# Experts: the scatter as an exact one-hot product of split sums, and another order around the last scatter

**Trace summary.** The page is one execution under the profiler, slowest core; times in us unless marked ns, Lnnn a source line. Parts: engine busy times, 40 slices in busy tenths (PEclk is TensorE's granted clock), DMA queues, the critical chain, the costliest instruction groups (busy, mean ns, idle before and its releaser), DMA issues.

```text
span 2794.7 us, 44754 instructions
## 1 busy us (share of the span) xinstructions
PE 2705.3 (97%) x19124; PEld 2305.5 (82%) x19124; DVE 2115.3 (76%) x2117; ACT 1628.4 (58%) x1637; POOL 146.3 (5%) x152
## 2 busy tenths in 40 slices
PE   8999999999999999999999999999899999988999
PEld 7977898887788787887878787778778988877997
DVE  6677654657788889898989898877666867766685
ACT  4554443455467677676767677746545645554563
POOL 1000000000000000000000000000520000051000
PEclk9999999999999999999999999999999999999999
DMA  6344554544478989898988999953214455312442
GB/s 220 136 167 170 185 186 161 183 151 149 157 273 343 345 345 343 339 349 328 357 331 340 343 357 348 355 185 115 77 61 162 182 188 179 107 63 85 167 181 106
DMA packets 90510, 616.16 MB, mean 220 GB/s; under 512 B 10704, under 2 KB 10960, under 8 KB 20656
## 3 DMA queue, kind: packets, MB, share of 16 engines
q1 hardware_dynamic: 85392, 598.61, 57.4%
q0 software_dynamic: 4896, 14.36, 2.1%
HBM read 611.88 MB, written 1.05 MB: 219 GB/s over the span
## 4 chain that ended last, share of the span: by engine, by line
PE 83%; DVE 10%; ACT 4%; issue 2%; DMA 0%; SPq 0%; DVEq 0%; ACTq 0%
PE ps L700 24%; PE ps L701 23%; PE ps L702 23%; DVE wlo L1737 3%; ACT whi L1322 1%; PE ps L1005 1%; PE ps L1036 1%; PE ps L1182 1%; PE ps L1026 1%; ACT s L1622 1%; PE ps L1161 1%; PE ps L1193 1%; DVE s L2104 0%; PE ps L909 0%; ACT W L1726 0%
## 5 line engine op out<-in xcount | busy, mean ns | idle before, releaser
L1737 DVE TENSOR_TENSOR wlo<-raw,whi 128x2048 fp32r<-128x2048 f32 (+3 forms) x588 | 1306.8, 2228 | 412.4 <-ACT whi L1322 403.9
L1322 ACT ACTIVATE whi<-raw 128x2048 fp32r<-128x2048 f32 (+3 forms) x588 | 1092.5, 1859 | 400.9 <-PE ps L702 384.3
L700 PE MATMUL ps<-whi,xTh 128*128 128x512 f32 (+5 forms) x1464 | 573.6, 392 | 12.0 <-issue 5.1
L702 PE MATMUL ps<-whi,xTl 128*128 128x512 f32 (+5 forms) x1464 | 563.8, 385 | 0.0
L701 PE MATMUL ps<-wlo,xTh 128*128 128x512 f32 (+5 forms) x1464 | 563.6, 385 | 0.0
L701 PE MATMUL ps<-xTl,whi 128*128 128x256 f32 x1480 | 418.2, 283 | 0.0
L700 PE MATMUL ps<-xTh,whi 128*128 128x256 f32 x1480 | 417.3, 282 | 0.0
L702 PE MATMUL ps<-xTh,wlo 128*128 128x256 f32 x1480 | 417.3, 282 | 0.0
L700 PEld LDWEIGHTS ps<-whi,xTh 128*128 128x128 f32 x1464 | 278.4, 190 | 72.6 <-issue 11.3
L702 PEld LDWEIGHTS ps<-whi,xTl 128*128 128x128 f32 x1464 | 277.9, 190 | 58.0
L701 PEld LDWEIGHTS ps<-wlo,xTh 128*128 128x128 f32 x1464 | 278.5, 190 | 53.4
(11 more groups left out here) (561 smaller groups left out, 3484.2 us busy)
## 6 DMA issues: line engine op xcount, KB each, us to landing
raw<-in_units_dram SPq DMA_DIRECT2D x544, 1024.0 KB, 4.9
raw<-in_units_dram SPq DMA_DIRECT2D x18, 512.0 KB, 3.5
raw<-in_units_dram SPq DMA_DIRECT2D x6, 768.0 KB, 6.3
raw<-in_units_dram SPq DMA_DIRECT2D x8, 544.0 KB, 3.5
raw<-in_units_dram SPq DMA_DIRECT2D x6, 688.0 KB, 4.1
g<-in_b_gate_dram POOLq DMA_DIRECT2D x16, 256.0 KB, 9.0
raw<-in_units_dram SPq DMA_DIRECT2D x4, 576.0 KB, 4.6
mk<-in_c_dn_dram POOLq DMA_DIRECT2D x2, 576.0 KB, 10.3
```

Source lines behind the costliest of these rows:

```text
L700: self.e.matmul(out, ah, bh, start=start, stop=False)
L702: return self.e.matmul(out, al, bh, start=False, stop=stop)
L1322: self.e.activation(self.m.hi[u % NHL][:, 0:n], self.m.raw[u % NRAW][:, 0:n], ACT.Copy) \
L1737: self.e.tensor_tensor(self.m.lo[u % NHL][:, 0:n], self.m.raw[u % NRAW][:, 0:n], self.m.hi[u % NHL][:, 0:n].bitcast(F32), ALU.subtract) \
```

**Timings so far.**

- time, median of 3 runs: 2798.68 us (2796.76 to 2802.83)
- the profiled execution's own time: 2796.86 us
- its span in the trace: 2794.7 us, granted clock 0.993
- busy share: PE, DVE, ACT: 97%, 76%, 58%
- the eight experts, first gather to last scatter: about 790 to 1826 us of the span
- FP32R matmuls of 512 columns, starts in the trace: 917.00, 917.24, 917.47, 917.71, 917.94 us
- first gather: starts with the high and with the low rows: 790.1 and 792.0 us, 16 matmuls each

**Computes.**

```python
def _swiglu(x, w1, w3, w2):
    return (jax.nn.silu(x @ w1) * (x @ w3)) @ w2

def _moe(x, w_router, w1, w3, w2):
    ...
    logits = (xt @ w_router).astype(jnp.float32)
    top_v, top_e = lax.top_k(logits, TOP_K)
    gates = jax.nn.softmax(top_v, axis=-1)
    ...
    yb = lax.map(run, (buf.reshape(n_blocks, EXPERT_BLOCK, D), block_e)).reshape(P, D)
    y = jnp.zeros((T, D), x.dtype).at[stok].add(yb[dest] * sg[:, None].astype(x.dtype))
    return y.reshape(B, S, D)
```

**Patch.**

- `sel`, the one-hot matrix without gates, is turned (into `selT`, two buffers) and used for the scatter; `selg` is gone. The expert's output is split in a high part (ScalarE) and a low part (VectorE) that lie in `hTe`, and the scatter is two FP32R products. VectorE multiplies by the gate as it adds to y.
- The next gather, which stood before `across(ex, 6)`, is cut in halves of 512 rows: one after the last e2 unit and before the last scatter, the other after the opening of the next e1. `across(ex, 6)` follows the first e2 unit.
- The opening stands at the end of the branch of the expert before; the turn stands between the two units of the first e1. The first scatter stands three units earlier.

```diff
@@ -94,6 +94,10 @@
             self.second(t, hl, second)
+
+    def expert_sum(self, cb):
+
+        return [h[:, 4 * cb:4 * cb + 4, :].rearrange("p (t a) n -> p t (a n)", t=2) for h in self.hTe]
@@ -173,8 +177,8 @@
             self.xs, self.iota = hl("xs", [128, 2, 1024], c0), t("iota", [128, 256], I16, c0)
-            self.sel, self.selg = t("sel", [128, 2, 256], F32R, c0), t("selg", [128, 2, 256], F32, c0)
-            self.selgT = t("selgT", [128, 2, 256], F32, c0)
+            self.sel = t("sel", [128, 2, 256], F32R, c0)
+            self.selT = [t(f"selT{k}", [128, 2, 256], F32R, c0) for k in range(2)]
             with ExitStack() as c1:
@@ -377,7 +381,8 @@
             o += [("rows",)] + pr[0] + [("rank",)] + pr[1][0:1] + [("count",)] + pr[1][1:2] + [("route",)] + pr[2][0:1]
-            o += [("counts",)] + pr[2][1:2] + [("gather", 0)]
+            o += [("counts",)] + pr[2][1:2]
+            o += [("gather", 0, 0), ("open", 0), ("gather", 0, 4)]
             self.moe()
@@ -387,22 +392,23 @@
             o += [("gains",)] if ex == 7 else []
-            o += [("begin", ex), ("turn", ex)]
+            o += [("begin", ex)]
             for cb in range(7):
-                o += self.gemm(("e1", ex, cb), "moe", m.xT, W1, "m", 8, 512 * cb, 512, xg)
+                e1 = self.gemm(("e1", ex, cb), "moe", m.xT, W1, "m", 8, 512 * cb, 512, xg)
+                o += e1 if cb else e1[0:1] + [("turn", ex)] + e1[1:2]
                 if cb > 0:
...
                     o += [("select", ex + 1)]
-            if ex < 7:
-                o += [("gather", ex + 1), ("across", ex, 6)]
             e2 = [self.gemm(("e2", ex, cb), "moe", m.hTe, W2, "m", 28, 512 * cb, 512, [("hTe", ex, c) for c in range(7)])
                   for cb in range(2)]
-            n = 3 if ex == 7 else 7
-            if ex == 7:
-                o += e2[0][0:1] + [("across", 7, 6)]
-            o += e2[0][ex == 7:] + e2[1][0:n] + [("scatter", ex, 0)] + e2[1][n:] + [("scatter", ex, 1), ("finish", ex)]
+            o += e2[0][0:1] + [("across", ex, 6)] + e2[0][1:] + e2[1][0:2] + [("rest", ex, 0)] + e2[1][2:4]
+            o += [("scatter", ex, 0)] + e2[1][4:]
+            o += [("gather", ex + 1, 0)] if ex < 7 else []
+            o += [("scatter", ex, 1)]
+            o += [("open", ex + 1), ("gather", ex + 1, 4)] if ex < 7 else []
+            o += [("finish", ex)]
@@ -733,7 +743,7 @@
         (xh, xl), kt, last = G.x, G.kt, j == len(G.units) - 1
-        begun = j == 0 and g == self.opened
+        begun = j == 0 and g[0] == "e1" and g[2] == 0
         if j == 0 and not begun:
@@ -749,6 +759,9 @@
             for need in G.needs:
+                self.e.wait_ge(*self.at(*need))
+        if j == 1 and g[0] == "e1" and g[2] == 0:
+            for need in G.needs[1::2]:
                 self.e.wait_ge(*self.at(*need))
@@ -962,18 +975,11 @@
-    def expert(self, ex, j0, j1):
-
-        self.turn(ex)
-        self.opened = ("e1", ex, 0)
-        self.open_expert(self.opened)
-        super().expert(ex, j0, j1)
-
     def open_expert(self, g):
...
         self.open.add(self.p.slot[g])
-        for need in G.needs:
+        for need in G.needs[0::2]:
             self.e.wait_ge(*self.at(*need))
@@ -993,27 +999,26 @@
-    def gather(self, ex):
+    def gather(self, ex, d0):
         e, m = self.e, self.m
         e.wait_ge(*self.at("sel", ex))
-        for half in range(2):
-            for d0 in (0, 4):
-                key = ("xg", ex, half, d0)
-                ps = self.fill(key, key)
-                for d in range(4):
-                    for q in range(2):
-                        ins = e.matmul(ps[:, d * 256:d * 256 + 256],
-                                       m.xs[half][:, q, (d0 + d) * 128:(d0 + d + 1) * 128], m.sel[:, q, :],
-                                       start=(q == 0), stop=(q == 1))
-                ins.then_inc(*self.up("mm_moe", ("full",) + key))
+        for half in (1, 0):
+            key = ("xg", ex, half, d0)
+            ps = self.fill(key, key)
+            for d in range(4):
+                for q in range(2):
+                    ins = e.matmul(ps[:, d * 256:d * 256 + 256], m.xs[half][:, q, (d0 + d) * 128:(d0 + d + 1) * 128],
+                                   m.sel[:, q, :], start=(q == 0), stop=(q == 1))
+            ins.then_inc(*self.up("mm_moe", ("full",) + key))
...
         e, m = self.e, self.m
-        ps = self.fill(("turn", ex), ("selgT", ex))
+        e.wait_ge(*self.at("sel", ex))
+        ps = self.fill(("turn", ex), ("selT", ex))
         for s in range(2):
...
                 o = s * 256 + q * 128
-                ins = e.transpose(ps[:, o:o + 128], m.selg[:, q, s * 128:s * 128 + 128], m.ident[:, :])
+                ins = e.transpose(ps[:, o:o + 128], m.sel[:, q, s * 128:s * 128 + 128].bitcast(F32), m.ident[:, :])
         ins.then_inc(*self.up("turned_moe", ("full", "turn", ex)))
@@ -1028,13 +1033,18 @@
         e, m = self.e, self.m
-        ps = self.fill(("sc", ex, cb), ("y", ex, cb))
-        e.wait_ge(*self.at("selgT", ex))
+        ps, T = self.fill(("sc", ex, cb), ("y", ex, cb)), m.selT[ex % 2]
+        high, low = m.expert_sum(cb)
+        e.wait_ge(*self.at("selT", ex))
+        e.wait_ge(*self.at("hiT", "ev", "e2", ex, cb))
+        for q in range(2):
+            for s in range(self.tiles):
+                e.matmul(ps[:, q * 512:q * 512 + 512], T[:, s, q * 128:q * 128 + 128], high[:, s, :], start=(s == 0), stop=False)
         e.wait_ge(*self.at("ev", "e2", ex, cb))
...
             for s in range(self.tiles):
-                ins = e.matmul(ps[:, q * 512:q * 512 + 512], m.selgT[:, s, q * 128:q * 128 + 128], m.hb[:, cb, s, :],
-                               start=(s == 0), stop=(s == self.tiles - 1))
+                ins = e.matmul(ps[:, q * 512:q * 512 + 512], T[:, s, q * 128:q * 128 + 128], low[:, s, :], start=False,
+                               stop=(s == self.tiles - 1))
             ins.then_inc(*self.up("mm_moe", ("full", "sc", ex, cb, q), ("full", "sc", ex, cb)))
@@ -1415,21 +1425,25 @@
         elif what == "gather":
-            for d0 in (0, 4):
-                key = ("xg", a[0], 0, d0)
-                e.wait_ge(*self.at("full", *key))
-                e.activation(m.xT[0][:, d0:d0 + 4, :], bands(self.psum(*key), 4), ACT.Copy) \
-                    .then_inc(*self.up("a_moe", key))
+            ex, d0 = a
+            key = ("xg", ex, 0, d0)
+            e.wait_ge(*self.at("full", *key))
+            e.activation(m.xT[0][:, d0:d0 + 4, :], bands(self.psum(*key), 4), ACT.Copy).then_inc(*self.up("a_moe", key))
         elif what == "turn":
             e.wait_ge(*self.at("full", "turn", a[0]))
-            e.activation(m.selgT[:, :, :], bands(self.psum("turn", a[0]), 4)[:, 0:2, :], ACT.Copy) \
-                .then_inc(*self.up("a_moe", ("selgT", a[0])))
+            if a[0] > 1:
+                e.wait_ge(*self.at("full", "sc", a[0] - 2, 1))
+            e.activation(m.selT[a[0] % 2][:, :, :], bands(self.psum("turn", a[0]), 4)[:, 0:2, :], ACT.Copy) \
+                .then_inc(*self.up("a_moe", ("selT", a[0])))
         elif what == "across":
...
                 .then_inc(*self.up("a_moe", ("hiT", "hTe", ex, cb)))
+        elif what == "rest":
+            e.wait_ge(*self.at("unit", self.p.unit[("e2", a[0], 1), 0]))
+            self.expert_high(*a)
         elif what == "rms":
@@ -1533,12 +1547,12 @@
             elif ex:
-                e.wait_ge(*self.at("full", "sc", ex - 1, cb))
+                e.wait_ge(*self.at("full", "ac", ex - 1, 6 - cb))
             e.activation(m.hb[:, cb % 2, 0:self.tiles, :], bands(ps)[:, 0:self.tiles, :], ACT.Sigmoid) \
...
         elif nm == "e2":
-            e.activation(m.hb[:, g[2], 0:self.tiles, :], bands(ps)[:, 0:self.tiles, :], ACT.Copy) \
-                .then_inc(*self.up("a_moe", ("ev",) + g))
+            if g[2]:
+                self.expert_high(*g[1:])
         elif nm == "dc":
@@ -1719,6 +1733,12 @@
                     .then_inc(*self.up("a_delta", ("qdT",) + K))
+
+    def expert_high(self, ex, cb):
+        g, n = ("e2", ex, cb), self.tiles
+        self.e.wait_ge(*self.at("full", *g))
+        self.e.activation(self.m.expert_sum(cb)[0][:, 0:n, :], bands(self.psum(*g))[:, 0:n, :], ACT.Copy) \
+            .then_inc(*self.up("a_moe", ("hiT", "ev") + g))
@@ -1837,13 +1857,13 @@
         elif what == "gather":
-            if a[0] == 0:
+            ex, d0 = a
+            key = ("xg", ex, 1, d0)
+            if a == (0, 0):
                 self.gated(2)
-            for d0 in (0, 4):
-                key = ("xg", a[0], 1, d0)
-                e.wait_ge(*self.at("full", *key))
-                e.tensor_copy(m.xT[1][:, d0:d0 + 4, :], bands(self.psum(*key), 4)).then_inc(*self.up("d_moe", key))
-            if a[0] == 0:
+            e.wait_ge(*self.at("full", *key))
+            e.tensor_copy(m.xT[1][:, d0:d0 + 4, :], bands(self.psum(*key), 4)).then_inc(*self.up("d_moe", key))
+            if a == (0, 4):
```

(32 more changed lines are left out.)

**Outcome.** The edit hardly moved the run time (+0.43%).

The changed kernel took 2810.97 us (median; 2806.9 to 2814.06) against 2798.68 us before: a ratio of 1.0043, 95% interval 1.0033 to 1.0053, 12.3 us slower. The profiled execution has a span of 2808.1 us and a granted clock of 0.991.

What follows compares the result with a forecast made beforehand. TensorE was taken to bound the experts: boundaries 6 us slower, ScalarE's branch 2 to 4 us, expert 0 about 1 us, less about 0.6 us at the last scatter, giving 2807 us, 8 us slower (range 2796 to 2822).

Steps and rivals of the forecast that it cites:

- e2: Not a forecast term: an expert's later matrix product on TensorE; the prediction counts from T, its last matmul's end.
- e1: Not a forecast term: an expert's first matrix product on TensorE; its second unit was forecast finished at T+11.8.
- the wait in front of the opening: At each boundary between experts, TensorE waits for VectorE's cast of the gathered half: opening not before T+3.7, 0.8 us idle.
- The scatter's price: Per expert, eight FP32R matmuls at 0.234 us replace eight at 0.43 us: 1.56 us less on TensorE, 12.5 us in all.
- ScalarE's late weight: At each boundary, the next weight's parts are ready at T+13.1, TensorE needs them at T+11.8: 1.3 us more lost.
- The branch: ScalarE's branch, hidden in its idle time before, now stands in the chain between experts: some 2 to 4 us in all.
- a usual boundary: Each of seven boundaries: 2.4 us lost, small waits of 0.3 us included, against 1.56 won; 0.9 slower, 6 in all.
- Expert 0: At the first expert, the gather split in halves was to lose about 1 us.
- The last scatter: At the end of the last expert, the scatter was to give back about 0.6 us.

**Why the prediction came true, and where it missed.**

The forecast was 2807 us (2796 to 2822), slower; measured were 2810.97 us. T is the end of an expert's last e2 product, so T+3.7 us is 3.7 us later; a boundary is the stretch between two experts, and there are seven.

**The main cause** is that TensorE's branch between two experts is no longer hidden. In the changed kernel TensorE needs 5.1 to 6.7 us from its last wait in front of the branch to the first matmul behind it. Before, that wait was for ScalarE's copy of the expert's sum and ended early enough: 5.2 us of scatter, turn and opening (the first nine matmuls of e1) stood behind it, and at six of seven boundaries there was no gap. The new form puts a later wait there, for the cast of the gathered half in front of the opening, behind the low part of the sum. With 4 us of work behind it TensorE stood for 1.0 to 2.6 us, at one boundary 3.4 us in two pieces: 12.2 us at the seven boundaries, against 1.3 us before. It is the largest part of some 26 us lost, against 12.5 us that the cheaper scatter gave back; the next is the wait in front of the opening, 5.9 us.

It was shown from both sides. With the new scatter put in the old order the kernel took 2822.4 us and TensorE stood 2.7 to 3.2 us at each branch. With the branch left out the same kernel took 2793.7 us, below the kernel before. With 3.4 us of idle matmuls in front of each branch six of seven gaps vanished and the time rose by 5 us and not by 27.

**The scatter's price** was forecast as 1.56 us less per expert, 3.43 against 1.87 us. This held: two of the new matmuls take 0.46 us by their starts.

**The wait in front of the opening** was forecast as 0.8 us, the opening at T+3.7 us. It came at T+3.68, and cost 0.83 to 0.86 us at all seven boundaries. The order that was named held too: VectorE's low part of a weight, then the low part of the sum, then the cast.

**ScalarE's late weight** was forecast to cost another 1.3 us per boundary, as ScalarE splits the next weight only behind its copy of the second gathered half. The chain was right to a tenth: ScalarE took the high part at T+8.89 and VectorE had the low part at T+13.11 us. The step failed all the same, for TensorE was not there in time to wait for it: it stood at its own branch first, and no more than 0.2 to 0.3 us showed. With the branch left out of the changed kernel the wait of 1.3 us stood at all seven boundaries. A wait that is worked out for one chain is only paid where no other wait on the same engine covers it.

**The branch** was forecast on the wrong engine: 2 to 4 us in all on ScalarE, an amount that no run shows. ScalarE had no gap there: its copy ran from 933.11 us for 1.02 us and the next weight's high part began at 934.03 us. Nothing was put down for TensorE, whose branch had seemed hidden behind nine matmuls; it cost 12.2 us. The sum for a usual boundary still came out at 2.4 us lost less 1.56 us won, because the gap at the branch, 1.2 to 1.4 us, was of the same size as the weight wait of 1.3 us that it covered. That the two sizes met was luck, and so in part was the total.

**The size.** The measured time is 4 us above the forecast, and the excess is in experts 0, 1 and 2: a longer stop (2.6 us, and 1.0 and 2.3 us), and behind it the clock at its lower level of 1.2 GHz, granted at 0.67 on the mean of 4 us, where matmuls came 0.43 us apart; 3.2 us for experts 1 and 2. The Trainium skill, TensorE: Matmul & The Clock Gate, part 1, tells of such a gate that closes after TensorE has idled. These traces agree only in part: with the new scatter in the old order 2.90 us of idle time at one boundary were followed by full pace, 0.234 us per matmul. Expert 0 lost 3.7 us and not 1, 2.7 us of it in one wait for a weight's low part. The last scatter gave back the forecast 0.6 us: 1.56 us less work, 0.9 us more of waits.

What the branch does in that time was not shown. The Trainium skill, Runtime: NRT & Kernel Launch, section Instruction fetch mechanics, says that a taken branch to code outside the fetched window has to wait for a DMA fetch of it. The runs agree as far as the gaps go away with the branch; that the time is a fetch is not shown. The Trainium skill, Advanced Engine Details and Errata, section Control Flow Timing, gives about 108 ns for a compare and branch; the gaps here, 1.0 to 3.2 us, are ten to thirty times that, so this instruction alone does not account for them.

Open is why the time from the last wait to the body is 5.1 to 5.4 us at six boundaries of the changed kernel and 6.7 us at another, and 5.9 to 6.5 us with the new scatter in the old order, where the same order before hid it in 5.2 us; and why some boundaries have a second stop within the body's first unit. Nor was it settled which stops bring the low clock. The kernel before without its branch was not run, so the scatter's gain is not measured apart from that of the branch.

**What to carry to other kernels.**

Ask of a branch on TensorE not what kind of work stands in front of it, but how much is queued behind the last wait in front of it; here a new wait of under 1 us there uncovered a stop of 3 us. A cheaper product that adds an operand's late part belongs where its wait has work behind it. And when two waits of one engine overlap, taking one away brings out the other: here the stretch with the eight experts gained 6.2 us by leaving out the branch, not 12.2 us and the 3.2 us of low clock, as 1.3 us of waits for a weight came out at each of seven boundaries.

**What the runs showed of the hardware that was not expected.**

- A branch on TensorE cost 5.1 to 6.7 us from the end of the last wait to the next matmul in the changed kernel, less what was queued; over the other kernels with a branch the same distance was 4.9 to 7.5 us where TensorE stood (from the first matmul behind the wait or, where the wait ended unseen, from the end of the work that it waited for). On ScalarE, at the same place, no idle time is to be seen.
- Stops of TensorE at experts 0 to 2 of the changed kernel (2.2 us, 2.4 us, 0.9 and 2.2 us, as the profile shows them) were followed by 3 to 4 us at half pace, 0.43 instead of 0.234 us per matmul, while with the new scatter in the old order a stop of 2.90 us was followed by full pace.
